# Modulation rows turned apart from their products, and the split expert operands moved out of the weight ring's fourth slot

### What does this kernel compute?

```python
def _layer(x, cond, lp, ffn, latent, ctx_k, ctx_v, s0):
    mod = jax.nn.silu(cond) @ lp['w_mod'] + lp['b_mod']       # (1024) @ (1024, 6144)
    sh1, sc1, g1, sh2, sc2, g2 = jnp.split(mod[:, None, :], 6, -1)
    h = x * (1 + sc1) + sh1
    mix, kb, vb, s = _mixer(h, lp, latent, ctx_k, ctx_v, s0)  # h @ w_in (7200 columns), three branches, @ w_out
    x = _ln(DN_ALPHA * x + g1 * mix, lp['ln_g'][0], lp['ln_b'][0])
    h = x * (1 + sc2) + sh2
    x = _ln(DN_ALPHA * x + g2 * ffn(h), lp['ln_g'][1], lp['ln_b'][1])
...
    for e in range(N_EXPERTS):                                # 8 experts, FF_EXPERT = 3584
        y = y + gates[:, e:e + 1] * _swiglu(t, wg[e], wu[e], wd[e])
```

### What does the change do?

It does two things.

- **Turns.** `mod_unit` keeps only the product; the wait for the copied rows and the turn become `mod_turn`, which TensorE runs later, after other products (between the two products of a merge gate, after the products of gate decays, and so on). ScalarE's `mod_rows` is cut likewise. Only the four units ahead of layer 0 keep the turn right behind the product. The rows of two units of layer 1 get a buffer of their own (`mrow3`).
- **Places.** In the experts all six split parts lie in the arena: the first four at 0 to 8192, the others at 10240 to 14336. The turned activations `eT_hi` and `eT_lo` move within the arena. The fourth slot then holds the experts' sum `moe_y` and the last layer norm's weights. The dense part keeps its places.

```diff
     def mod(l, i):
-        p("mod", l, i), p("modT", l, i)
+        p("mod", l, i)
         u(("mod", l, i), ("mod", l, i))
+
+    def mod_turn(l, i):
+        p("modT", l, i)
...
             if l and g == 0:
+                mod_turn(l, 4)
                 mod(l, 5)
             p("v", l, g)
+            if l and g == 0:
+                mod_turn(l, 5)
...
+        mod(l, 6)
         p("rope", l)
-        mod(l, 6)
         p("cum", l, 0), p("cum", l, 1)
+        mod_turn(l, 6)
         p("qb", l, 0), p("qb", l, 1), u(("qb", l), ("qb", l, 1))
         mod(l, 7)
-        mg(l, 0)
+        mg(l, 0, turn=7)
...
         mod(l, 10)
-        for g in range(G):
-            p("mT", l, g, 0), p("mT", l, g, 1)
+        p("mT", l, 0, 0), p("mT", l, 0, 1)
+        mod_turn(l, 10)
+        p("mT", l, 1, 0), p("mT", l, 1, 1)
...
             p("h2T", l, g, 0), p("h2T", l, g, 1)
+            if g == 0:
+                mod_turn(l, 11)
...
+                    p("G", i, 0), p("G", i, 1)
+                    if i - 1 in EARLY:
+                        mod_turn(1, i - 1)
+                    p("U", i, 0), p("U", i, 1)
...
         htok = carve(G * D)
-        sil, act = carve(512), carve(1024)
-        moe_y = carve(G * D)
-        ln2 = carve(2 * D)
+        act = carve(1024)
+        carve(3584)
+        sil = carve(512)
         gbc2 = carve(G * D)
+        ln2 = [arena[:, 23040:25088], ring[:, 3 * W + 2 * D:4 * W]]
+        moe_y = ring[:, 3 * W:3 * W + G * D]
...
-        eT_hi, eT_lo = arena_r[:, 10240:13824], arena_r[:, 13824:17408]
+        eT_hi, eT_lo = arena_r[:, 20992:24576], arena_r[:, 14336:17920]
...
         def split_part(j):
 
             s = j % PARTS
-            b = ring_r[:, s * 2 * PART:(s + 1) * 2 * PART] if s < 2 else arena_r[:, (s - 2) * 2 * PART:(s - 1) * 2 * PART]
-            return b[:, 0:PART], b[:, PART:2 * PART]
+            b = s * 2 * PART if s < 4 else 10240 + (s - 4) * 2 * PART
+            return arena_r[:, b:b + PART], arena_r[:, b + PART:b + 2 * PART]
...
                 full(ins, "mod", l, i)
+
+            def mod_turn(l, i, buf):
+
                 copied("mod", l, i)
                 turned(("modT", l, i), [buf[:, j * P:(j + 1) * P] for j in range(4)])
```

More of the change, by code:

```diff
@@ L120, in w_token, with mg @@
         u((name, l), (name, l, G - 1))
-    def mg(l, n):
-        p("mg", l, 0, n), p("mg", l, 1, n)
+    def mg(l, n, turn=None):
+        p("mg", l, 0, n)
+        if turn is not None:
+            mod_turn(l, turn)
+        p("mg", l, 1, n)
         u((MG[n], l), ("mg", l, 1, n))
     for i in EARLY:
-        mod(0, i)
+        mod(0, i), mod_turn(0, i)
     for l in range(DEPTH):
@@ L144, in plan @@
             mod(l, 4)
-        p("gda", l), p("q", l), p("k", l)
+        p("gda", l)
+        if l == 0:
+            mod_turn(l, 4)
+        p("q", l), p("k", l)
         u(("qk", l), ("k", l))
@@ L149, in plan @@
         p("glog", l, 0), p("glog", l, 1)
+        if l == 0:
+            mod_turn(l, 5)
         p("kb", l, 0), p("kb", l, 1), u(("kb", l), ("kb", l, 1))
+        mod(l, 6)
         p("rope", l)
-        mod(l, 6)
         p("cum", l, 0), p("cum", l, 1)
+        mod_turn(l, 6)
         p("qb", l, 0), p("qb", l, 1), u(("qb", l), ("qb", l, 1))
         mod(l, 7)
-        mg(l, 0)
+        mg(l, 0, turn=7)
         mod(l, 8)
         p("keT", l, 0), p("att", l, 0, 0), p("att", l, 0, 1)
-        mg(l, 1)
+        mg(l, 1, turn=8)
         mod(l, 9)
         p("kv", l, 0, 0), p("kv", l, 0, 1)
-        mg(l, 2)
+        mg(l, 2, turn=9)
         p("o", l, 0)
@@ L212, in plan @@
                 if i:
-                    p("G", i, 0), p("G", i, 1), p("U", i, 0), p("U", i, 1)
+                    p("G", i, 0), p("G", i, 1)
+                    if i - 1 in EARLY:
+                        mod_turn(1, i - 1)
+                    p("U", i, 0), p("U", i, 1)
                     u(("wg", i), ("G", i, 1)), u(("wu", i), ("U", i, 1))
@@ L400, in build @@
         mrow2 = arena[:, 17408:17920]
+        mrow3 = arena[:, 12288:12800]
         sil_d, act_d = arena[:, 18432:19456], arena[:, 19456:20480]
         ftmp = arena[:, 20480:20992]
-        at[0] = 17408
+        at[0] = 17920
         htok = carve(G * D)
-        sil, act = carve(512), carve(1024)
-        moe_y = carve(G * D)
-        ln2 = carve(2 * D)
+        act = carve(1024)
+        carve(3584)
+        sil = carve(512)
         gbc2 = carve(G * D)
+        ln2 = [arena[:, 23040:25088], ring[:, 3 * W + 2 * D:4 * W]]
+        moe_y = ring[:, 3 * W:3 * W + G * D]
         S, wcol, gslot, zeros = A[:, 0:256], stat[:, 56:58], stat[:, 58:59], z[:, 256:384]
@@ L416, in build @@
         ring_r = nc.alloc_sbuf_tensor_at("ring_r", [P, W], F32R, offset=nc.lookup_mloc(ring).addr + 4 * 3 * W)
-        arena_r = nc.alloc_sbuf_tensor_at("arena_r", [P, 23040], F32R, offset=nc.lookup_mloc(arena).addr)
+        arena_r = nc.alloc_sbuf_tensor_at("arena_r", [P, 27136], F32R, offset=nc.lookup_mloc(arena).addr)
         hg_hi, hg_lo = arena_r[:, 8192:9216], arena_r[:, 9216:10240]
-        eT_hi, eT_lo = arena_r[:, 10240:13824], arena_r[:, 13824:17408]
+        eT_hi, eT_lo = arena_r[:, 20992:24576], arena_r[:, 14336:17920]
         h_hi, h_lo = arena_r[:, 4096:6144], arena_r[:, 20992:23040]
@@ L429, in early_part @@
             if phase_of(j) == "dense":
-                return split_part(s)
+                b = (s % 2) * 2 * PART
+                b = ring_r[:, b:b + 2 * PART] if s < 2 else arena_r[:, b:b + 2 * PART]
+                return b[:, 0:PART], b[:, PART:2 * PART]
             b = (0, 2048, 15360, 17408)[s]
@@ L705, in _ @@
                 pool.wait_ge(kv_stored, 32 * (l + 1))
-                load_ln(ln2, l, 1)
+                load_ln(ln2[l], l, 1)
             for g, out in enumerate((y_prompt, y_sample)):
@@ L831, in _ @@
                 mod_unit(0, i, mrow)
+                mod_turn(0, i, mrow)
             for l in range(DEPTH):
@@ L837, in _ @@
                 if l:
-                    mod_unit(l, 4, mrow2)
+                    mod_unit(l, 4, mrow3)
                 for g in range(G):
@@ L847, in _ @@
                     if l and g == 0:
-                        mod_unit(l, 5, mrow2)
+                        mod_turn(l, 4, mrow3)
+                        mod_unit(l, 5, mrow3)
                     copied("hT", l, g, 0), copied("hT", l, g, 1)
@@ L851, in _ @@
                     token_unit("v", [g])
+                    if l and g == 0:
+                        mod_turn(l, 5, mrow3)
                 token_unit("vb", range(G)), token_unit("r", range(G))
@@ L862, in _ @@
                 full(ins, "gda", l)
+                if l == 0:
+                    mod_turn(l, 4, mrow)
                 features("qk", l)
@@ L872, in _ @@
                     full(mm(o_, gdaT[:, g * P:(g + 1) * P], gup[:, :], start=True, stop=True), "glog", l, g)
+                if l == 0:
+                    mod_turn(l, 5, mrow)
                 features("kb", l)
+                mod_unit(l, 6, mrow)
                 o_ = claim("rope", l)
@@ L880, in _ @@
                 full(ins, "rope", l)
-                mod_unit(l, 6, mrow)
                 for g in range(G):
@@ L891, in _ @@
                     full(ins, "cum", l, g)
+                mod_turn(l, 6, mrow)
                 features("qb", l)
@@ L943, in gla_turn, with mgate @@
                     turned(("oT", l, g), [o[:, g * 512 + j * P:g * 512 + (j + 1) * P] for j in range(4)])
-                def mgate(n):
+                def mgate(n, turn=None):
                     w = arrived((MG[n], l))
-                    tokens_times(("mg", l, 0, n), hTk(0), w), tokens_times(("mg", l, 1, n), hTk(1), w)
-                mgate(0)
+                    tokens_times(("mg", l, 0, n), hTk(0), w)
+                    if turn is not None:
+                        mod_turn(l, turn, mrow)
+                    tokens_times(("mg", l, 1, n), hTk(1), w)
+                mgate(0, turn=7)
                 mod_unit(l, 8, mrow)
                 gla_scores(0)
-                mgate(1)
+                mgate(1, turn=8)
                 mod_unit(l, 9, mrow)
                 gla_states(0)
-                mgate(2)
+                mgate(2, turn=9)
                 gla_out(0)
@@ L1051, in _ @@
                                                  for j in range(4)])
+                    if g == 0:
+                        mod_turn(l, 10, mrow)
                 for g in range(G):
@@ L1066, in _ @@
                         turned(("h2T", l, g, h), [x[:, g * D + (4 * h + j) * P:g * D + (4 * h + j + 1) * P] for j in range(4)])
+                    if g == 0:
+                        mod_turn(l, 11, mrow)
                     copied("h2T", l, g, 0), copied("h2T", l, g, 1)
@@ L1085, in _ @@
                             dense_columns("wg", "G", i, range(G))
+                            if i - 1 in EARLY:
+                                mod_turn(1, i - 1, mrow2)
                             dense_columns("wu", "U", i, range(G))
```

(25 more changed lines are left out.)

### What does the profiler show before the change?

How to read it: one execution, slowest core, us unless ns; L and a number is a source line. 1 busy time by engine, 2 the same in 40 slices (tenths; PEclk the granted TensorE clock), 3 DMA queues, 4 the chain that set the end, 5 groups by cost and what they waited for, 6 DMA issues and landing times.

```text
span 2050.9 us, 25166 instructions
## 1 busy us (share of the span) xinstructions
PE 1901.2 (93%) x9102; PEld 1422.6 (69%) x9102; DVE 1461.4 (71%) x1795; ACT 1143.0 (56%) x1358; POOL 29.8 (1%) x53
## 2 busy tenths in 40 slices
PE   4999999789996999998699999999999999999994
PEld 1775464467884874553488888888888888888883
DVE  1447863434546448853598998989989899898995
ACT  2452232234433451331487887778878788787872
POOL 1000010000000000000000000000000000000000
PEclk8999999889997999999799999999999999999997
DMA  9555442546655645341599999999999999999990
GB/s 344 200 205 205 169 168 84 188 143 236 220 184 187 210 165 201 113 150 41 182 362 361 339 365 341 359 341 357 363 335 365 343 353 366 333 366 344 353 366 24
DMA packets 226992, 529.61 MB, mean 258 GB/s; under 512 B 4824, under 2 KB 7328, under 8 KB 226928
## 3 DMA queue, kind: packets, MB, share of 16 engines
q1 hardware_dynamic: 222848, 516.96, 69.9%
q0 software_dynamic: 3168, 9.80, 1.5%
q10 hardware_dynamic: 912, 1.97, 0.3%
HBM read 526.10 MB, written 2.62 MB: 258 GB/s over the span
## 4 chain that ended last, share of the span: by engine, by line
PE 88%; DVE 5%; ACT 3%; issue 2%; DMA 1%; ACTq 0%; DVEq 0%; POOL 0%; SPq 0%; POOLq 0%
PE ps L808 20%; PE ps L809 19%; PE ps L810 19%; PE ps L741 14%; PE ps L762 2%; PE ps L765 2%; PE ps L764 2%; PE ps L1142 2%; PE ps L775 2%; PE ps L798 1%; PE ps L1163 1%; DMA ring<-in_w_mod 1%; ACT arena L1255 1%; PE ps L1039 1%; ACT hT L1313 0%
## 5 line engine op out<-in xcount | busy, mean ns | idle before, releaser
L2097 DVE TENSOR_TENSOR arena_r<-ring,arena_r 128x1024 fp32r<-128x1024 f32 x448 | 539.9, 1223 | 38.2 <-ACT arena_r L1547 16.5
L1547 ACT ACTIVATE arena_r<-ring 128x1024 fp32r<-128x1024 f32 x448 | 474.1, 1061 | 118.9 <-PE ps L810 116.0
L808 PE MATMUL ps<-arena_r 128*128 128x512 f32 x1128 | 449.3, 398 | 22.5 <-DVE arena_r L1599 14.1
L809 PE MATMUL ps<-arena_r 128*128 128x512 f32 x1128 | 442.5, 392 | 0.0
L810 PE MATMUL ps<-arena_r 128*128 128x512 f32 x1128 | 413.2, 392 | 0.0
L2097 DVE TENSOR_TENSOR ring_r<-ring,ring_r 128x1024 fp32r<-128x1024 f32 x224 | 271.0, 1223 | 40.7 <-ACT ring_r L1547 37.7
L1547 ACT ACTIVATE ring_r<-ring 128x1024 fp32r<-128x1024 f32 x224 | 235.8, 1060 | 61.0 <-PE ps L810 59.6
L808 PEld LDWEIGHTS ps<-arena_r 128*128 128x128 f32 x1128 | 214.6, 190 | 68.1 <-issue 23.3
L808 PE MATMUL ps<-ring_r,arena_r 128*128 128x512 f32 (+1 forms) x592 | 239.4, 404 | 16.7 <-DVE ring_r L1599 8.3
L810 PEld LDWEIGHTS ps<-arena_r 128*128 128x128 f32 x1128 | 214.6, 190 | 46.9
L809 PEld LDWEIGHTS ps<-arena_r 128*128 128x128 f32 x1128 | 215.0, 191 | 44.3
(11 more groups left out here) (243 smaller groups left out, 1897.4 us busy)
## 6 DMA issues: line engine op xcount, KB each, us to landing
ring<-in_moe_w_gate SPq DMA_DIRECT2D x56, 2048.0 KB, 7.8
ring<-in_moe_w_up SPq DMA_DIRECT2D x56, 2048.0 KB, 8.0
ring<-in_moe_w_down SPq DMA_DIRECT2D x56, 2048.0 KB, 8.9
ring<-in_w_in SPq DMA_DIRECT2D x28, 2048.0 KB, 10.6
ring<-in_w_mod SPq DMA_DIRECT2D x24, 2048.0 KB, 9.0
ring<-in_ffd_w_gate SPq DMA_DIRECT2D x5, 2048.0 KB, 10.8
ring<-in_ffd_w_up SPq DMA_DIRECT2D x5, 2048.0 KB, 7.7
ring<-in_ffd_w_down SPq DMA_DIRECT2D x5, 2048.0 KB, 7.6
```

Source lines behind the costliest of these rows:

```text
L808: mm(o_, hi, w_hi[:, n], start=start, stop=False)
L809: mm(o_, hi, w_lo[:, n], start=False, stop=False)
L1547: act_(split_part(j)[0], raw_part(j), ACT.Copy).then_inc(part_hi, 1)
L2097: V.tensor_tensor(w_lo, raw_part(j), w_hi.bitcast(F32), ALU.subtract).then_inc(part_lo, 1)
```

### How fast was the old version?

| | before |
|---|---|
| device time, median of 3 runs (lowest to highest) | 2048.93 us (2047.83 to 2052.78) |
| the profiled execution: its own time / its span | 2053.18 us / 2050.9 us |
| busy: TensorE, VectorE, ScalarE | 1901.2, 1461.4, 1143.0 us |
| granted clock of TensorE, mean | 0.966 |
| DMA, mean over the span | 258 GB/s |

### What was expected?

The prediction took TensorE to bound the kernel, with DMA and VectorE close behind. From 2049 us it took 14 for the turns and 6 for the places, giving 2029 us, with a range of 2020 to 2041.

### What happened to the run time?

New time over old: 0.988, so faster.

The kernel takes 2023.68 us (median of 4 runs, 2022.94 to 2025.97), against 2049.08 us before (4 runs, 2047.83 to 2052.78): a ratio of 0.988, with a 95% interval of 0.9866 to 0.9894, or 25.4 us less. The profiled execution took 2024.39 us, with a span of 2022.2.

The account below looks back on a forecast made before the run.

Parts of the forecast that it names:

- TensorE bounds the kernel, DMA and VectorE keep pace: Nearly everywhere the change acts: TensorE is busy nine tenths of most slices; DMA and VectorE, close behind, wait for it.
- The turns, 14 us: Layers 0 and 1: 20 TensorE waits for ScalarE's copies, 20.4 us, less 4 and 2 given back, bring about 14 us.
- The places, 6 us: Experts: 1,344 of 4,032 matmuls save 5 ns outside the fourth slot, 6.7 us, counted as 6 for untried places.
- The slower side: Experts: new places slow 4,032 reads by 5 ns, 20 us, giving about 2055 us despite the turns; chance of slower 0.04.

### Why the prediction came out right in the whole, and where its terms missed

The kernel fell from 2049.08 to 2023.68 us, 25.4 us; forecast were 2029 us with a range of 2020 to 2041. Two causes bear it, and each was run by itself: TensorE no longer waits for ScalarE's copies of the modulation rows, and in the experts it no longer reads split weights from the ring's fourth slot, where its matmuls start 5 to 6 ns further apart. With the turns set apart alone the kernel took 2035.19 us, 12.9 less than the 2048.04 of the kernel before beside it. With the new places alone it took 2036.98 us, 11.1 less.

**TensorE bounds the kernel, DMA and VectorE keep pace.** Right for the experts. With a sixty-fourth of the expert weights loaded the kernel took 2048.67 us, no less than before, and TensorE stayed busy throughout the experts. That VectorE keeps pace did not hold ahead of them: in the dense part and at the norms VectorE took back what was won, see below.

**The turns, 14 us.** The step took the 20.4 us of 20 waits for ScalarE's copy and gave back 4 us where TensorE would wait longer for VectorE at the merge and the norms, and 2 in the attention parts. The sum was close, at 12.9 us, but its parts were laid out wrongly, so part of that closeness is luck. All 20 waits did go. Take the kernel with the turns alone and the one with the places alone, whose fronts differ in the turns alone. Between them the waits for VectorE grew by more than was given back: at the norms from 16.2 to 19.2, at the first split parts of layer 1 from 14.1 to 16.0, at one product of the dense part from 1.5 to 5.2, at the merge from 2.9 to 5.0, at the product of the gate decays from 2.7 to 3.6; 11.6 us in all. Against this, TensorE's busy time ahead of the first gather fell from 883.3 to 881.1 us. I take that for matmuls that no longer run dry around a wait, but no run tests it. With the waits for copies down from 23.4 to 2.9 us, these make 11.1 of the 11.7 us by which the first gather came earlier. In the attention parts nothing was given back: the lead, by which the kernel with the turns alone reached the same work earlier, was 4.2 us at the scores of layer 0 and 4.8 at the first norm's gate rows behind them, 9.4 and 9.9 in layer 1. The last two modulation units of layer 1, whose waits I had counted among those that bring little, brought time: the lead grew from 9.9 to 11.7 us across them. The dense part and the mixer's output ahead of it brought almost nothing: the lead was 4.8 us at the norm before them and 5.0 at the gate columns of layer 1, though one copy's wait of 3.10 us lay in the dense part. There the next product waited 5.16 us for VectorE in place of 1.54. Also, the 64 matmuls of the mixer's output took 29.40 us for 27.70, at a mean granted clock of 0.94 for 1.00. Of six profiles with the old turns, that of the kernel before showed 29.25 us there too, so how far the turns cause that is open.

**The places, 6 us.** This is the term that was mis-sized; with the new places alone the kernel took 11.1 us less. The step read: matmuls with weights in the slot start 233 ns apart, the next 24 228, so a third of 4,032 matmuls saves 5 ns. It compared the slot with a mean of four arena parts, whose first was itself slowed by the slot ahead of it. Over all experts, where six parts of six matmuls take turns, the two parts in the slot fell by 5.6 and 6.3 ns a matmul, and the part right behind them by 3.7: 15.6 ns x 672 matmuls is 10.5 us, of the 11.0 by which the experts shortened (1014.0 to 1003.0). The part behind, which the step left out, makes 2.5 of them.

**Why the slot costs.** The main cause of the places' gain is that TensorE reads its moving operand more slowly from the ring's fourth slot than from the arena. With a single part of six in the slot, that part rose from 231.3 to 236.5 ns a matmul and the next from 227.2 to 230.9, and the kernel took 2045.08 us. With that part only read there, and written elsewhere, both stayed as slow (236.7 and 231.0; 2044.02 us). With it only written there, and another block read, both were fast (231.2 and 227.3; 2037.05 us). With the DMA share cut from 0.97 to 0.02, the old places kept their 236.3, 233.6 and 234.3 ns. And at the end of the last expert of the kernel that only reads the slot, with ScalarE, VectorE, GpSimd and DMA all idle, the part read from it took 1.40 us and the one before it, from the arena, 1.36. Nor does it hang on where in the arena the stationary operand lies: with one part in the slot, that part took 236.5 ns a matmul in the gate and up products and 236.4 in the down products, which take theirs from another place. That neither incoming loads nor the writes of other engines slow TensorE's reads agrees with the Trainium skill, "SBUF — State Buffer", section "SBUF: two separate sides", which keeps DMA and engine ports apart and says that PE's and ACT's ports wait on nobody. What it is in the slot's address that makes a read slower, and why the part behind pays too, is open: no run moved the slot to another address, or tried the stationary operands there.

**The slower side.** I feared that the new places would slow all reads in the experts by 5 ns, for 2055 us. They did not: parts four to six kept their times within 0.4 ns.

### What carries over to other kernels?

A wait that sits in the bounding engine's stream is worth moving away even where it is under a microsecond, but credit it only up to the next wait for another engine: of 20.4 us of waits removed here, about 12.9 became time. When operands of one product lie in two regions, take start-to-start times part by part before pricing a move, and look at the part behind each boundary too; a mean over the neighbours priced 6.7 us where the parts, taken one by one, show 10.5. Then look for the same pattern elsewhere. The dense part still reads the slot: in its down product 24 matmuls from it take 5.60 us and the next 24, from the arena, 5.48, where 24 at 226.7 ns would take 5.44. Such a round of 48 loses 0.20 us, and the dense part has 16 of full width, so by this estimate some 3 us are left there; no run tried it. A difference of 6 ns in 230 is worth the look when the loop runs 4,032 times.

### What did the runs show of the hardware that I had not expected?

- The speed of a stream of 512-column matmuls depends on where the streamed weights lie in SBUF: 1.40 us for six from one 16 KB stretch of a partition, 1.36 us from another, at a granted clock of 1.00, also while every other engine and DMA were idle.
- The slowness outlasts the read: the six matmuls that follow, from a fast region, took 1.38 to 1.40 us.
- The matmuls of even the fast parts start 226.9 to 231.2 ns apart in the mean, and 226.7 in the second half of a weight unit. For 512 columns, the Trainium skill, "TensorE: Matmul & The Clock Gate", section "Wait — 56ns, not 53.3ns?", has 215.7 ns at the full clock; these products, of float32r operands with a new weight load each, did not reach that, and the measurement decides.
- The two kernels with the old places and the old turns, one with full and one with hardly any loads, gave the same part times to 0.3 ns. Such intervals settle what the total times, scattering by 2 to 6 us, can't.
